# A second transformer block on one core: input projection, forgetting attention, recurrent branch and output projection as one row of 112 product steps

**Profiler page.** How to read it: one execution, slowest core, us unless ns; L and a number is a source line. 1 busy time by engine, 2 the same in 40 slices (tenths; PEclk the granted TensorE clock), 3 DMA queues, 4 the chain that set the end, 5 groups by cost and what they waited for, 6 DMA issues and landing times.

```text
span 3080.7 us, 37848 instructions
## 1 busy us (share of the span) xinstructions
PE 2861.3 (93%) x12771; PEld 2328.6 (76%) x12771; DVE 1973.5 (64%) x2208; ACT 1470.6 (48%) x1756; POOL 13.0 (0%) x21
## 2 busy tenths in 40 slices
PE   3799999999998999999999899785889999999989
PEld 3587876788876788888888688564778887878767
DVE  6877866677777455545545544448464558989864
ACT  3456454444444444444344444424354447777763
POOL 0000000000000000000000000000000000000000
PEclk8799999999999999999999999857989999999999
DMA  9977777688886566656666577402245569999964
GB/s 336 353 218 251 245 235 232 191 295 278 276 276 198 164 197 187 196 184 192 191 193 190 143 192 191 130 8 65 86 164 190 187 196 349 359 360 358 366 224 143
DMA packets 347291, 676.88 MB, mean 220 GB/s; under 512 B 23800, under 2 KB 114320, under 8 KB 346656
## 3 DMA queue, kind: packets, MB, share of 16 engines
q1 hardware_dynamic: 345664, 669.29, 66.2%
q0 software_dynamic: 1504, 5.95, 0.6%
HBM read 673.04 MB, written 2.10 MB: 219 GB/s over the span
## 4 chain that ended last, share of the span: by engine, by line
PE 84%; DVE 9%; ACT 3%; issue 2%; DMA 1%; DVEq 0%; ACTq 0%; SPq 0%; POOLq 0%
PE bank L697 26%; PE bank L699 26%; PE bank L698 26%; DVE big L2016 2%; DVE wlo L2061 1%; ACT big L1361 0%; PE bank L1145 0%; PE bank L795 0%; DVE alo L1899 0%; PE bank L1230 0%; DVE big L2472 0%; PE bank L1142 0%; DVE big L2437 0%; ACT whi L1345 0%; DVE wlo L1873 0%
## 5 line engine op out<-in xcount | busy, mean ns | idle before, releaser
L697 PE MATMUL bank<-whi,ahi 128*128 128x512 f32 x2400 | 950.9, 396 | 35.4 <-DVE wlo L2061 25.4
L1861 DVE TENSOR_TENSOR wlo<-raw,whi 128x1024 fp32r<-128x1024 f32 x540 | 653.6, 1224 | 484.9 <-ACT whi L1339 480.0
L699 PE MATMUL bank<-whi,alo 128*128 128x512 f32 x2400 | 939.9, 392 | 0.0
L698 PE MATMUL bank<-wlo,ahi 128*128 128x512 f32 x2400 | 939.4, 391 | 0.0
L1339 ACT ACTIVATE whi<-raw 128x1024 fp32r<-128x1024 f32 x540 | 567.4, 1059 | 580.3 <-PE bank L699 522.2
L697 PEld LDWEIGHTS bank<-whi,ahi 128*128 128x128 f32 x2400 | 454.3, 189 | 133.1 <-issue 29.3
L699 PEld LDWEIGHTS bank<-whi,alo 128*128 128x128 f32 x2400 | 453.5, 189 | 96.5
L698 PEld LDWEIGHTS bank<-wlo,ahi 128*128 128x128 f32 x2400 | 454.3, 189 | 92.5 <-issue 0.5
L2061 DVE TENSOR_TENSOR wlo<-raw,whi 128x1024 fp32r<-128x1024 f32 x280 | 341.4, 1223 | 201.4 <-ACT whi L1332 198.7
L1332 ACT ACTIVATE whi<-raw 128x1024 fp32r<-128x1024 f32 x280 | 295.4, 1059 | 336.0 <-PE bank L699 272.2
L697 PE MATMUL bank<-whi,bhi 128*128 128x512 f32 x944 | 370.7, 393 | 32.6 <-DVE wlo L1861 32.6
(11 more groups left out here) (459 smaller groups left out, 1856.8 us busy)
## 6 DMA issues: line engine op xcount, KB each, us to landing
raw<-in_w_in SPq DMA_DIRECT2D x296, 512.0 KB, 4.5
raw<-in_w_ada SPq DMA_DIRECT2D x192, 512.0 KB, 5.2
raw<-in_w_ffn_in SPq DMA_DIRECT2D x352, 256.0 KB, 3.3
raw<-in_w_expert_gate SPq DMA_DIRECT2D x128, 512.0 KB, 5.3
raw<-in_w_expert_up SPq DMA_DIRECT2D x128, 512.0 KB, 6.2
raw<-in_w_expert_down SPq DMA_DIRECT2D x128, 512.0 KB, 6.5
raw<-in_w_ffn_out SPq DMA_DIRECT2D x88, 512.0 KB, 4.3
raw<-in_w_out SPq DMA_DIRECT2D x64, 512.0 KB, 4.5
```

Of the source, the lines that this page charges most:

```text
L697: mm(o, shi[:, kc, T], whi[:, s, c], start=st, stop=False)
L698: mm(o, shi[:, kc, T], wlo[:, s, c], start=False, stop=False)
L699: ins = mm(o, slo[:, kc, T], whi[:, s, c], start=False, stop=en)
L1861: V.tensor_tensor(wlo[:, t % 4], raw[:, t % 8], whi[:, t % 4].bitcast(F32), ALU.subtract)\
```

**Old kernel.**

| | before |
|---|---|
| median of 3 runs | 3083.34 us (3082.22 to 3084.9) |
| the profiled execution | 3082.51 us |
| its span, first to last instruction | 3080.7 us |
| mean granted TensorE clock in it | 0.957 of full |
| HBM read | 673.04 MB, 219 GB/s over the span |

**Reference program.**

```python
hn = rms_norm_2(h, mix_norm[i])
proj = hn @ w_in[i]                       # 2048 x (3072 + 8 + 2048)
q = rms_norm_2(proj[..., COL_Q:COL_K].reshape(b, s, ATT_HEADS, HEAD_DIM), q_norm[i])   # 8 heads of 128
k = rms_norm_2(proj[..., COL_K:COL_V].reshape(b, s, ATT_HEADS, HEAD_DIM), k_norm[i])
log_f = jax.nn.log_sigmoid(proj[..., COL_F:COL_RX] + b_forget[i])
att_out = forgetting_attention(q, k, v, log_f)     # softmax(q k^T / sqrt(128) + c_t - c_s) v, c = cumsum(log_f)
rx = causal_depthwise_conv(proj[..., COL_RX:COL_RG], conv_w[i], conv_b[i])
r, i = sigmoid(rx_blocks @ w_a + b_a), sigmoid(rx_blocks @ w_i + b_i)
a = exp(-8 * r * softplus(-lam));  u = sqrt(1 - a**2) * (i * rx)
rnn = scan(h_t = a_t * h_{t-1} + u_t)
rnn_out = gelu(proj[..., COL_RG:D_IN_PROJ], approximate=True) * rnn
h = h + concatenate([att_out, rnn_out]) @ w_out[i]
```

**Modification.** The three stops after the input projection, attention and the recurrent branch are gone. The 80 tiles of the input projection and the 32 of the output projection become steps p = 0 to 111 of one row. After tile p TensorE does the small work of step p (`fox_pe`, `rnn_pe`); ACT and DVE do theirs (`block2_work`) before they split tile p + 4. The column groups are taken in a new order: the branch's input first, then halves of q, k and v, then the branch's gate. The output projection takes the attention half of its first two groups before their recurrent half. The two rank-one products that add the decay to the logits become one product over 40 rows; the two reciprocals of 1024 columns become a logarithm and an exponential on ACT; the forget columns' product stands after tile 3; the gate products write other banks and are spread over the steps; POOL fetches its constants and the gate weights right after the norm. A few semaphore increments elsewhere (`y_step`, `prod_step`, `ple_sum`) go.

The core of the diff:

```diff
+        STEPS2, OUT2_STEP = 112, 80
+        RX, Q, K, V, RG = 3072, 0, 1024, 2048, 4096
+        GROUPS2 = (RX, RX + COLS, Q, K, V, Q + COLS, K + COLS, V + COLS, RG, RG + COLS)
+        OUT2_ORDER = [(g, 4 * half + s) for half in range(2) for g in range(2) for s in range(4)]
+        OUT2_ORDER += [(g, s) for g in (2, 3) for s in range(8)]
+        RX_STEP, RG_STEP = (9, 10, 12, 13, 17, 18, 20, 21), (74, 76, 80, 81)
+        FOX_NORM, FOX_STEP = (33, 56), (39, 42, 45, 48, 63, 66, 69, 72)
+        RNN_TANH, RNN_GELU = 24, (77, 82)
...
+            for p in range(OUT2_STEP):
+                col = GROUPS2[p // 8]
+                col += F_COLS if col >= RX else 0
+                load(t_proj2 + p, w_in2_v[:, 2 * (p % 8):2 * (p % 8) + 2, col:col + COLS])
+            for i, (g, s) in enumerate(OUT2_ORDER):
+                load(t_out2 + i, w_out2_v[:, 2 * s:2 * s + 2, g * COLS:(g + 1) * COLS])
...
-            wait_stage(pool, ST_PROJ2)
+            pool.wait_ge(S("norm_lo"), N3_SPLIT)
             fetch("foxc_landed", region(big, F_CAUS, 2 * P), I["consts"][:, C_CAUSNEG:C_CAUSNEG + 2 * P])
-            wait_stage(pool, ST_FOX)
...
+            def fox_pe(p):
...
+                if p == 5:
+                    pe.wait_ge(S("foxc_landed"), 16)
+                    pe.wait_ge(S("fox_f"), 1)
...
+                for h in range(FOX_HEADS):
+                    at, n = p - FOX_STEP[h], 6 + h
...
+                    if at == 0:
+                        pe.wait_ge(S("qk_scaled"), 3 + h // 4)
...
+                    elif at == 2:
+                        pe.wait_ge(S("att_qkt"), 2 * (n + 1))
+                        pe.wait_ge(S("fox_ck"), h + 1)
+                        pe.wait_ge(S("att_log"), n)
...
+                            mm(Z[:, zs], q[:, qs], k[:, ks], start=True, stop=False)
+                            ins = mm(Z[:, zs], fox_cq[:, qs], fox_ck[:, h % 2, ks], start=False, stop=True)
+                        ins.then_inc(S("att_S"), 1)
+                    elif at == 5:
+                        pe.wait_ge(S("att_P"), DIL_SLOTS + h + 1)
...
+            def rnn_pe(p):
...
+                    if p == RX_STEP[k] + 2:
+                        pe.wait_ge(S("wrec_landed"), 32)
+                        pe.wait_ge(S("rnn_xc"), k + 1)
...
+                    if p == RG_STEP[j]:
...
+                        pe.wait_ge(S("att_log"), 6 + FOX_HEADS)
...
+            start("n3", lambda k, g, par: block2_tile(k))
+            pe.wait_ge(S("side2_landed"), 32)
+            side_products(8, 2, forget_bias[:])
+            for p in range(STEPS2):
+                if p >= 4:
+                    block2_tile(p)
+                if p == 1:
+                    side_flip(8, 2)
+                fox_pe(p)
+                rnn_pe(p)
             stage_end(pe, "pe")
...
+            def fox_norm_act(p):
...
+                        act.wait_ge(S("rnn_scan"), 2)
+                        A(SQ2[at], qk_half(at, half), ACT.Square).then_inc(S("qk_sq"), 1)
...
+            def rnn_act(p):
...
+                    if p == RNN_TANH + i:
...
+                            ins = A(r_m[i][:, k % 4], r_r[:, k], ACT.Tanh, scale=r_k8[:, k:k + 1])
...
+                    if p == RNN_TANH + 2:
+                        chain.step(A(r_v[i], r_m[i], ACT.Ln, bias=1.0))
+                    if p == RNN_TANH + 3:
+                        A(r_v[i], r_v[i], ACT.Exp, scale=-0.5).then_inc(S("rnn_v"), 1)
+                    if p == RNN_TANH + 4 + i:
...
+                            A(r_a[:, k], r_r[:, k], ACT.Exp, scale=r_nk8[:, k:k + 1]).then_inc(S("rnn_a"), 1)
+                    if p == RNN_TANH + 6:
+                        A(r_m[i], r_m[i], ACT.Sqrt, scale=2.0).then_inc(S("rnn_sqrt"), 1)
...
+                if p == 2:
+                    fl, e1 = stat[:, 32:48], stat[:, 8:16]
+                    act.wait_ge(S("side_done"), 2)
...
+                    A(fl, fl, ACT.Ln, bias=1.0).then_inc(S("fox_ln"), 1)
...
+            for p in range(4, STEPS2 + 4):
+                block2_work(p - 4)
+                if p < STEPS2:
+                    split_hi(t_proj2 + p, 0)
...
+            def fox_dve(p):
+                a, caus = ATT["fox"], region(big, F_CAUS, P)
+                if p == 3:
+                    step(V.memset(region(big, F_FP, TB * C_ROWS), 0.0))
...
+                    ins.then_inc(S("fox_f"), 1)
...
+            def rnn_dve(p):
+                lam_dve(p)
...
+                    if p == RNN_TANH + 4 + i:
+                        dve.wait_ge(S("rnn_v"), i + 1)
+                        step(V.tensor_tensor(r_i[:, H], r_i[:, H], r_v[i], ALU.mult))
+                    if p == RNN_TANH + 6 + i:
+                        dve.wait_ge(S("rnn_sqrt"), i + 1)
+                        step(V.tensor_tensor(r_i[:, H], r_i[:, H], r_m[i], ALU.mult))
+                    if p == RNN_TANH + 7 + i:
+                        dve.wait_ge(S("rnn_a"), 4 * (i + 1))
+                        for k in range(4 * i, 4 * i + 4):
+                            ins = V.tensor_tensor_scan(r_xc[:, k], r_a[:, k], r_i[:, k], 0.0, ALU.mult, ALU.add)
+                        ins.then_inc(S("rnn_scan"), 1)
...
+            for p in range(4, STEPS2 + 4):
+                block2_work(p - 4)
+                if p < STEPS2:
+                    split_lo(t_proj2 + p, 0)
             stage_end(dve, "dve")
```

More of the change, by code:

```diff
@@ L638, in program, with qk_half @@
         SQ1 = region(xf, 256, 3072).rearrange("p (r n) -> p r n", r=2)
-        SQ2F = region(big, T2, 2048).rearrange("p (r n) -> p r n", r=2)
+        SQ2 = [proj2[:, b, RG:RG + 1024].rearrange("p (i n) -> p i n", i=2) for b in range(TB)]
+        def qk_half(b, half):
+            qk = proj2[:, b, 0:2048].rearrange("p (i n) -> p i n", i=2)
+            return qk[:, :, half * COLS:(half + 1) * COLS]
         f_logit = stat[:, 48:64].rearrange("p (b n) -> p b n", b=TB)
@@ L1125, in attention, with block2_tile @@
[L1125 to L1139, removed]
+            def block2_tile(p):
+                if p < OUT2_STEP:
+                    q, s = p // 8, p % 8
+                    n, shi, slo, first, last = n_proj2 + q, ahi, alo, s == 0, s == 7
+                    pair = 2 * (q % 2)
+                else:
+                    g, s = OUT2_ORDER[p - OUT2_STEP]
+                    n, shi, slo, first, last, pair = n_out2 + g, bhi, blo, s == 0, s == 7, 2 * (g % 2)
+                    if s < 4:
+                        pe.wait_ge(S("att_out"), DIL_SLOTS + 2 * s + 2)
+                    else:
+                        pe.wait_ge(S("rnn_lo"), 1 + (s - 4) // 2)
+                if first:
+                    group_free(n)
+                products(t_proj2 + p, 0, [(shi, slo, 2 * s), (shi, slo, 2 * s + 1)], (pair, pair + 1), first, last)
@@ L1147, in attention @@
[L1147 to L1173, removed]
@@ L1724, in _ @@
-            act.wait_ge(S("fox_c"), 1)
-            for q in range(4):
-                A(big[0:1, F_CROW + q * 512:F_CROW + (q + 1) * 512], bank[q][0:1, :], ACT.Copy).then_inc(S("fox_crow"), 1)
-            qk_squares("fox", [(proj2, b, c, 1024) for c in (0, 1024) for b in range(TB)], SQ2F)
-            attention("fox")
-            stage_end(act, "act")
-            chain.step(A(stat[:, 16:24], vec[:, V_LAM:V_LAM + 8], ACT.Abs))
-            A(stat[:, 16:24], stat[:, 16:24], ACT.Exp, scale=-1.0).then_inc(S("rnn_elam"), 1)
@@ L1747, in _ @@
-            act.wait_ge(S("rnn_k8"), 1)
-            act.wait_ge(S("rnn_sig"), 16)
-            for k in range(RNN_CHUNKS):
-                A(r_m[k // 4][:, k % 4], r_r[:, k], ACT.Tanh, scale=r_k8[:, k:k + 1]).then_inc(S("rnn_tanh"), 1)
-            act.wait_ge(S("rnn_g3"), 1)
-            A(r_g, r_g, ACT.Tanh, scale=0.7978845608028654).then_inc(S("rnn_gt"), 1)
-            act.wait_ge(S("rnn_xc"), 8)
-            for k in range(RNN_CHUNKS):
-                A(r_a[:, k], r_r[:, k], ACT.Exp, scale=r_nk8[:, k:k + 1]).then_inc(S("rnn_a"), 1)
@@ L1756, in _ @@
-            for i, H in enumerate(RNN_HALVES):
-                act.wait_ge(S("rnn_m"), i + 1)
-                A(r_m[i], r_m[i], ACT.Sqrt).then_inc(S("rnn_sqrt"), 1)
-            for i, H in enumerate(RNN_HALVES):
-                act.wait_ge(S("rnn_out"), i + 1)
-                A(bhi[:, 8 + 4 * i:12 + 4 * i, :], r_g[:, H], ACT.Copy).then_inc(S("rnn_hi"), 1)
-            drive(act, 4, 8, gemm_split(t_out2), {11: skip_evac(n_out2)}, prologue=False)
+            def fox_norm_act(p):
+                for half in range(2):
+                    at = p - FOX_NORM[half]
+                    if at in (0, 1):
+                        act.wait_ge(evac_dve if at else evac_act, group2_done(K + COLS * half))
+                        act.wait_ge(S("rnn_scan"), 2)
+                        A(SQ2[at], qk_half(at, half), ACT.Square).then_inc(S("qk_sq"), 1)
+                    elif at == 3:
+                        act.wait_ge(S("qk_var"), 3 + half)
+                        A(stat[:, 16:32], stat[:, 16:32], ACT.Sqrt).then_inc(S("qk_std"), 1)
```

603 lines of the change are left out of this document (312 added, 291 removed).

**Estimate beforehand.** Bound: TensorE, waiting at attention and the recurrent branch and returning at half clock. Row 345.2 + 4.1 + 5.5 + 1.1 + 1.1 + 2.7 = 359.7 us for 463.6, 103.9 less: about 2979 us, range from no waits (2964) to 3004.

**Effect.** The kernel now needs 3.2% less time.

The changed kernel takes 2984.35 us (median of 4 runs, 2982.82 to 2986.35) against 3083.35 us of the kernel before on the same chip: a ratio of 0.9679, 95% interval 0.9662 to 0.9696. The profiled execution was the longest of the four, 2986.35 us with a span of 2984.5 us.

What follows compares the result with a forecast made beforehand.

Steps and rivals of the forecast that it cites:

- the likeliest case: Whole kernel: waits within about half and twice the summed 14.5 us, range 2970 to 2988 us, chance 0.62.
- small work on TensorE: Between the row's tiles: eight heads 18.2 us, running sums 0.6, recurrent branch's transposes and gate products 9.5.
- interruptions: Tiles with small work on both sides: 41 interruptions at 0.13 us each, 5.3 us.
- waits and clock behind the forget columns: After tile 3: TensorE waits 1.9 us at tile 4 and 2.2 before the running sums, together 4.1.
- burst with its clock: Recurrent work after tile 23: waits of 2.8, 1.0 and 1.7 us, together 5.5, plus 1.1 for a clock fall.
- step 74: Output gate's transposes wait for the last head's masked logits on DVE, about 1.1 us.
- the rest: Remaining short waits across the row, taken from the first block's row: 2.7 us.
- Table switches: Rival: in the recurrent burst, three ACT table switches cost double, TensorE waits 3.8 us more, 2983 us; chance 0.03.
- bursts bite harder: Rival: burst and start waits double, the clock falls, each head waits 0.8 us; 24.8 us excess, 3004 us; chance 0.18.
- all hidden: Rival: no wait anywhere in the row, 118.4 us less, 2964 us; chance 0.12.
- the clock stays down: Rival: steps 9 to 81, with small work, run at half clock, 2.40 us more a tile, 3187 us; chance 0.03.
- no effect: Rival: some wait serializes the row's tiles and small work, and the 104 us come back; chance 0.02.

Runs made afterwards that it cites:

- the kernel with the new start: Against the changed kernel, ACT splits tiles 4 and 5 first, and the flip, log-sigmoid, gates' small operations and sums come later; 2978.09 us.
- the kernel whose only wait is 0.45 us: Changed kernel plus earlier tile 4 and 5 splits, decay over 128 rows, scans apart, heads later, gate transposes not waiting; 2967.91 us.

**Why the prediction was right, and which terms were off.**

The forecast of 2979 us lies 5.4 below the measured median, inside the range and inside the likeliest case's own. From profiled execution to profiled execution 103.9 us were forecast and 96.2 came: 4.1 of the difference lie in the row, 3.6 before and behind it. Term by term for the row, predicted and measured (PE's timeline from the start of one group of instructions to the start of the next, a tile taken at 2.72 us, what a tile takes beyond it counted to its interruption or wait):

| term | predicted us | measured us |
|---|---|---|
| 112 tiles | 304.7 | 304.7 |
| forget columns, with the wait at their flip | 6.9 | 6.9 |
| small work on TensorE | 28.3 | 35.4 |
| interruptions | 5.3 | 5.7 |
| waits and clock behind the forget columns | 4.1 | 4.5 |
| burst with its clock | 6.6 | 4.1 |
| step 74 | 1.1 | 1.1 |
| the rest | 2.7 | 1.4 |
| sum | 359.7 | 363.8 |

*The mechanism* was right: a stop costs its idle time and a tile at half clock, and the small work fits between tiles at about 0.13 us an interruption. That the sum came within 4.1 us is in part luck: the small work is 7.1 dearer than priced, the burst and the rest 3.8 cheaper. The new column order, the earlier fetches and the dropped semaphore increments, priced at nothing, were not tried apart.

*Small work* is the term that was mis-sized. The step "0.57 for the logits, 0.57 for the decay (one product over 40 rows with the same columns)" took the decay as one more product of its columns. It is that at 72 and at 128 rows (1.12 us a head against 1.14 priced); at 40 rows a head takes 0.84 more than priced, 6.7 us for eight. The rows that the prediction reads do not show it, but the trace of before does, at half clock (0.50), in attention's decay products over one row:

```profile
2009.36 0.63 PE L1146 MATMUL bank<-big 1*128 1x128 f32 x2
2009.92 1.22 PE L1142 MATMUL bank<-big 128*128 128x256 f32 x2
2011.07 1.22 PE L1145 MATMUL bank<-ones,big 1*128 1x256 f32 x2
2012.08 1.06 PE L1146 MATMUL bank<-big 1*128 1x256 f32 x2
2013.07 0.90 PE L770 MATMUL bank<-ident,big 128*128 128x128 f32 x3
```

From start to start the product over 128 rows, with a change of rows on both sides, takes 1.15 us, and the two over one row, with a change on one side, 1.01 and 0.99 for as many columns: about 0.15 us on each side of a change, 0.3 for the whole. The term could have been priced from there. The gate products went the other way: 0.67 us a chunk in six of the eight where 0.86 stood, 1.1 us in all. The heads' transposes and products with v cost 1.3 more than priced.

*Start.* The 1.9 us at tile 4 was met to 0.02. The 2.2 us before the sums did not show in the profiled execution, because the clock had fallen by then and TensorE came to the sums late: tiles 4 and 5 took 8.3 us in place of 5.4. In all seven experiments that keep this start it stood there, as 1.71 to 1.74 us:

```profile
1781.81 0.38 PE L1129 MATMUL bank<-big 128*40 128x128 f32 x2 [1.74 <-DVE big L2424]
```

(PE's timeline of the kernel with the decay over 128 rows; behind it follows a half clock of 3.4 us.) With 1.92 that is 3.6 of the forecast's 4.1. The step that was missing is the clock, which the sum prices in the burst and not here: the half clock costs 2.9 us at tiles 4 and 5 of the profiled execution, and behind the sums of that experiment four tiles took 12.6 us in place of 11.0. The flip's wait of 0.46 is no new one: the forget columns' 6.9 held it already (6.90 us long, 6.44 busy).

*Burst.* Predicted 2.8, 1.0 and 1.7, measured 2.12, 0.43 and 1.56, at the tiles and the step named. The 1.1 for the clock is nothing: whether it falls after tile 35's wait or not, the first head starts when DVE has scaled q and k. In the kernel with the decay over 128 rows it did fall there, and the way from the first tile of the burst to the end of the first head's transposes took 49.07 us in both, with 0.73 us of wait in place of 1.56 at its end.

*Table switches.* ACT's timeline in the burst, with the split before and the logarithm after the load:

```profile
1848.11 1.06 ACT L1352 ACTIVATE whi<-raw 128x1024 fp32r<-128x1024 f32 x1
1849.19 1.28 ACT L1757 ACT_TABLE_LOAD   x1
1850.48 2.15 ACT L1757 ACTIVATE big<-big 128x1024 f32<-128x1024 f32 x2
```

The load begins 0.02 us after the split's end and the logarithm 0.01 us after the load; the burst's other two loads stand within 0.02 us of their neighbours too. The second cost that the Trainium skill, "ScalarE: Activation LUTs", section "What ACT_TABLE_LOAD costs", adds as a drain is not there, and that rival falls. So do the others: *bursts bite harder*, no wait is longer than 2.12 us and no head waits after the first; *all hidden*, 7.6 us of wait; *the clock stays down* and *no effect*, by the windows.

**What to carry to other kernels.**

Price a merged row as tiles plus small work plus the few places where an in-order engine's work stands close ahead of a split; those places can be named beforehand from due times, and each can be moved away by a few steps. A product over fewer rows than its neighbours should be priced at its switches, not only at its columns: padding with zeros was cheaper than 40 rows. Look for such a price in the whole trace of before, at half clock too. A fall of the clock costs only where TensorE, and not another engine, sets the next step, as in the burst here.

**What the runs showed of the hardware that was not expected.**

The same wait at the same place is followed by a lower clock in one execution and not in another. After the 2.12 us at tile 35 it stayed at 1.00 in the changed kernel and in the kernel with the new start, and was at one half for 3.4 us in the four kernels that change only the decay's product; ten us around that wait, windows view, in the changed kernel and in the one with 128 rows:

```profile
1870.00:1880.00 10.00, 7.45 (x32) 5.50 (x31) 8.95 (x12) 3.55 (x4) 0.00 (x0) 1.00 0.48 128
```

```profile
1870.00:1880.00 10.00, 7.88 (x28) 6.07 (x27) 8.95 (x12) 3.29 (x5) 0.00 (x0) 0.83 0.48 115
```

The 1.13 us at step 74 did the same: half clock for 3.4 us in three experiments, none in the other five executions that have the wait. Up to tile 35 the changed kernel and the four do the same instructions, apart from the number of rows in a few small operations of two of them; each was profiled once, and what decides stays open. A row with waits of one to two us is therefore not only longer but also less sure; in the kernel whose only wait is 0.45 us the clock held from end to end.
